# Layer 1 of a two-layer hybrid block: the S5 states, sample outputs, GELU argument and gate placed three steps later

## What was changed

In layer 1 alone (the second number of each pair) three steps are added to the places of s5_states (6 to 9), the matmuls s5_out_sample (7 to 10), s5_gelu_argument (8 to 11), GELU's sigmoid and the product behind it (9 to 12), and the gate's matmuls glu (10 to 13); the gate's sigmoids and the last product go from 11 to 15. The operations themselves stay the same.

```diff
-    _plan((14, 7)[_l], ("s5_out_sample",), layers=(_l,))
+    _plan((14, 10)[_l], ("s5_out_sample",), layers=(_l,))
...
-    _plan((18, 10)[_l], ("glu", 0), ("glu", 1), layers=(_l,))
+    _plan((18, 13)[_l], ("glu", 0), ("glu", 1), layers=(_l,))
...
-                if c == (17, 9)[l]:
+                if c == (17, 12)[l]:
                     act.wait_ge(gelarg_ready, l + 1)
                     act.activation(gel, gel, ACT.Sigmoid, scale=GELU_C1).then_inc(gel_ready, 1)
-                if c == (19, 11)[l]:
+                if c == (19, 15)[l]:
                     for m in range(2):
                         b, fu = got(l, ("glu", m))
                         act.activation(gel[:, m, :], b[:, 0:T], ACT.Sigmoid, bias=pv(l, "glu_b")[:, m:m + 1]).then_inc(gel_ready, 1)
...
-                if c == (14, 6)[l]:
+                if c == (14, 9)[l]:
                     s5_states(l)
-                if c == (16, 8)[l]:
+                if c == (16, 11)[l]:
                     s5_gelu_argument(l)
...
-                if c == (17, 9)[l]:
+                if c == (17, 12)[l]:
                     dve.wait_ge(gel_ready, 3 * l + 1)
                     put(tt(Y, Y, gel, ALU.mult), gelu_done)
...
-                if c == (19, 11)[l]:
+                if c == (19, 15)[l]:
                     dve.wait_ge(gel_ready, 3 * l + 3)
                     put(tt(Y, Y, gel, ALU.mult), glu_done)
```

## What the kernel has to compute

```python
proj = jnp.einsum('btd,de->bte', x, w_in)
# S5: complex diagonal state space model, one 64-dim state per 16-channel group
bu_re = jnp.einsum('btgc,gnc->btgn', uf, bb_re)
bu_im = jnp.einsum('btgc,gnc->btgn', uf, bb_im)
_, _, xr, xi = lax.associative_scan(_s5_combine, (ar, ai, bu_re, bu_im), axis=1)
y = (jnp.einsum('gcn,btgn->btgc', c_re.astype(f32), xr)
     - jnp.einsum('gcn,btgn->btgc', c_im.astype(f32), xi))
y = y.reshape(bsz, t, S5_WIDTH) + d * uf.reshape(bsz, t, S5_WIDTH)
return y, xr[:, -1].astype(x0_re.dtype), xi[:, -1].astype(x0_im.dtype)
...
y5 = jax.nn.gelu(y5)
y5 = y5 * jax.nn.sigmoid(y5 @ s5_glu_w + s5_glu_b)
mixed = jnp.concatenate([o_hg, o_rt, y5], axis=-1).astype(x.dtype) @ w_out
x = _layer_norm(ALPHA * x + mixed, ln1_w, ln1_b)
ff = jnp.square(jax.nn.relu(x @ w_up)) @ w_down
x = _layer_norm(ALPHA * x + ff, ln2_w, ln2_b)
```

## The kernel as it stood

| | us |
|---|---|
| median of 3 runs | 759.94 |
| lowest, highest | 757.15, 760.45 |
| the profiled execution | 761.0 |
| its span | 759.2 |

### Profiler output for the unedited kernel

The page is one execution under the profiler, slowest core; times in us unless marked ns, Lnnn a source line. Parts: engine busy times, 40 slices in busy tenths (PEclk is TensorE's granted clock), DMA queues, the critical chain, the costliest instruction groups (busy, mean ns, idle before and its releaser), DMA issues.

```text
span 759.2 us, 17333 instructions
## 1 busy us (share of the span) xinstructions
PE 720.5 (95%) x7150; PEld 660.5 (87%) x7150; DVE 531.9 (70%) x959; ACT 397.6 (52%) x756; POOL 43.2 (6%) x58
## 2 busy tenths in 40 slices
PE   5989899989999999999989899999999999999994
PEld 4877767869899999999979797877889999999993
DVE  7996874267787988875775977434779876555474
ACT  4514033355687666773458323243658865577342
POOL 5000012100000000000030001010000000000001
PEclk9999979999999999999989899999999999999998
DMA  8631212546365555564514312322636555555531
GB/s 340 213 111 36 83 56 92 183 154 196 127 201 173 170 192 186 175 193 148 189 57 140 97 47 85 129 91 86 220 114 198 186 172 189 175 191 174 189 112 58
DMA packets 30718, 112.50 MB, mean 148 GB/s; under 512 B 3536, under 2 KB 3744, under 8 KB 30256
## 3 DMA queue, kind: packets, MB, share of 16 engines
q1 hardware_dynamic: 28080, 100.78, 41.6%
q0 software_dynamic: 1984, 9.54, 3.3%
q10 hardware_dynamic: 576, 1.08, 0.4%
HBM read 107.20 MB, written 4.18 MB: 147 GB/s over the span
## 4 chain that ended last, share of the span: by engine, by line
PE 76%; DVE 7%; ACT 2%; issue 1%; DMA 1%; DVEq 0%; ACTq 0%
PE stream L1061 19%; PE stream L1062 18%; PE stream L1063 18%; PE stream L1036 10%; DVE w_low L1586 1%; DMA w_raw<-in_weights 1%; PE mix L768 1%; PE mix L801 1%; PE mix L691 1%; PE mix L841 1%; ACT w_high L1120 1%; PE mix L863 1%; PE mix L963 1%; PE mix L899 0%; PE mix L813 0%
## 5 line engine op out<-in xcount | busy, mean ns | idle before, releaser
L1586 DVE TENSOR_TENSOR w_low<-w_raw,w_high 128x1024 fp32r<-128x1024 f32 x153 | 187.3, 1224 | 101.9 <-ACT w_high L1120 100.7
L1120 ACT ACTIVATE w_high<-w_raw 128x1024 fp32r<-128x1024 f32 x153 | 161.9, 1058 | 142.4 <-PE stream L1063 128.6
L1061 PE MATMUL stream<-h_high,w_high 128*128 128x264 f32 x512 | 146.3, 286 | 0.0
L1063 PE MATMUL stream<-h_high,w_low 128*128 128x264 f32 x512 | 145.1, 283 | 0.0
L1062 PE MATMUL stream<-h_low,w_high 128*128 128x264 f32 x512 | 145.0, 283 | 0.0
L1036 PE MATMUL stream<-X,w_raw 128*128 128x264 f32 x528 | 132.7, 405 | 10.1 <-DMA w_raw<-in_weights 7.9
L1061 PE MATMUL stream<-a_high,w_high 128*128 128x264 f32 x456 | 134.7, 295 | 5.5 <-issue 2.9
L1062 PE MATMUL stream<-a_low,w_high 128*128 128x264 f32 x456 | 131.4, 288 | 0.0
L1063 PE MATMUL stream<-a_high,w_low 128*128 128x264 f32 x456 | 131.2, 288 | 0.0
L1036 PEld LDWEIGHTS stream<-X,w_raw 128*128 128x128 f32 x528 | 101.6, 198 | 33.1 <-DMA w_raw<-in_weights 8.3
L1061 PEld LDWEIGHTS stream<-h_high,w_high 128*128 128x128 f32 x512 | 96.4, 188 | 0.5 <-DVE h_low L2143 0.4
(11 more groups left out here) (387 smaller groups left out, 987.3 us busy)
## 6 DMA issues: line engine op xcount, KB each, us to landing
w_raw<-in_weights SPq DMA_DIRECT2D x190, 512.0 KB, 3.6
mats<-in_matrices POOLq DMA_DIRECT2D x2, 1024.0 KB, 5.6
S_hg<-in_state_hg POOLq DMA_DIRECT2D x2, 768.0 KB, 7.3
out_hg_s<-S_hg POOLq DMA_DIRECT2D x2, 768.0 KB, 3.7
consts<-in_constants POOLq DMA_DIRECT2D x1, 1499.5 KB, 9.6
X<-in_xT ACTq DMA_DIRECT2D x4, 264.0 KB, 4.9
out_y<-X SPq DMA_DIRECT2D x4, 264.0 KB, 2.1
S_rt<-in_state_rt POOLq DMA_DIRECT2D x2, 512.0 KB, 8.6
```

The costliest lines, as they stand in the source:

```text
L1061: pe.matmul(bnk[:, 0:width], wh, xh, start=(first and kk == 0), stop=False)
L1063: mm = pe.matmul(bnk[:, 0:width], wl, xh, start=False, stop=(last and kk == 7))
L1120: act.activation(w_high[:, n % SPLIT_SLOTS, :], w_raw[:, n % RAW_SLOTS, :], ACT.Copy).then_inc(high_ready, 1)
L1586: put(tt(w_low[:, n % SPLIT_SLOTS, :], w_raw[:, n % RAW_SLOTS, :], w_high[:, n % SPLIT_SLOTS, :].bitcast(F32), ALU.subtract), low_ready)
```

## Timing with the edit

Run time went up by 0.51%.

| | before | after |
|---|---|---|
| median us | 758.59 (20 runs) | 762.99 (20 runs) |
| lowest, highest us | 754.50, 763.26 | 757.88, 770.14 |
| ratio, 95% interval | | 1.0051 (1.0031 to 1.0071) |

The change makes the kernel slower by half a per cent, about 3.9 us. The medians in the table are 4.4 us apart; the ratio leaves out one slow run of the changed kernel, its highest (770.14 us). Beside the changed kernel, the kernel before was run again, so its median rests on more runs here than ahead of the prediction.

The account below looks back on a forecast made before the run. VectorE and TensorE were taken to pace each other; about -5.5 us won early is lost to PSUM bank waits, giving +2 us at equal clocks, plus +2 to +3 us for the clock: 764.0 us, range 758.8 to 768.8.

Parts of the forecast that it names:

- Main cause: Step 14: the second sample product inherits the gate's bank, freed only behind two copies and a sigmoid; +1.7 us.
- What the early steps win: Steps 7 and 8: moving the states away removes TensorE waits of 1.03 and 1.41 us and lower-clock time; about -5.5 us locally.
- The bank of the sample inputs, step 9: Step 9: level 1 inherits the S5 sample inputs' bank, which only the moved states free; about 2 us of stall.
- The merge that frees the banks of HGRN2's level 3, step 11: Step 11: sample transposes wait about 3 us for banks freed by VectorE's merge; TensorE starts step 12 some 1.8 us ahead.
- The gate's matmuls: At the start of step 12 TensorE still owes the gate's matmuls, 2 us, against its lead.
- The last product in step 15: Step 15: the last product adds 0.7 us to VectorE, of which 0.4 us is counted.
- The sum: Layer 1's local gains and new waits together: +2 us at equal clocks, before the clock's share.
- The clock: Step 11's 3 us stall should lower TensorE's clock again, outside VectorE's shadow: a further +2 to +3 us beyond what is saved.

## Looking back

### Why the prediction was right

The forecast was 764.0 us, 4.06 us above the 759.94 us known then; measured were 762.99 us and a ratio of 1.0051, 3.9 us. The interval of the ratio (1.0031 to 1.0071) holds 0.5%, so it is open on which side of that mark the loss lies. In what follows a step is one weight chunk with the small units behind it. The small units of TensorE take four PSUM banks in a fixed turn, and each waits until the unit four places ahead of it has been read.

- **Main cause.** In the changed kernel the second sample product of step 14 gets the PSUM bank in which the gate's result lies, and ScalarE reads that only in step 15, behind two copies. TensorE waits 1.93 us and in some executions runs what follows at the lower clock (6.21 us for the next chunk against 3.83). With the gate alone moved the kernel took 764.36 us (1.0062), as much as the changed kernel loses (1.0051 and 1.0061), and 758.42 us (0.9988) when its sigmoids went one step less far; the intervals don't touch. In the changed kernel itself, with only the gate's sigmoids put one step earlier, the ratio to the kernel before fell from 1.0061 to 1.0021. The prediction had this stall at 1.7 us, from the copies' 1.09 us and a sigmoid's 0.48 us.
- **What the early steps win.** It said that moving the states away from step 6 takes off two waits of 1.03 and 1.41 us (both stood in step 7) and a stretch at the lower clock put at 3 us, 5.5 us together. The waits were gone, and at the end of step 8's chunk TensorE stood 5.6 us ahead. The agreement is partly luck: about 0.5 us of the lead are the sample outputs' matmuls, which it then still owed, and step 8's chunk took 3.17 us in place of 5.30, which is 2.1 us for the clock.
- **The bank of the sample inputs, step 9.** About 2 us of stall was forecast; it was 1.64 us.
- **The merge that frees the banks of HGRN2's level 3, step 11.** About 3 us of stall was forecast, with the early gain down to 1.8 us at the start of step 12. The stall was 1.60 us in one profile, because the clock had already fallen in step 10, and 2.83 us in the other, where it had not. The lead at the start of step 12's chunk was 2.2 us in the first and 1.9 us in the second. That VectorE holds this point however early TensorE comes was shown by the kernel in which the bank of step 9 was freed early: the wait in step 11 grew to 3.52 us and the kernel took 766.34 us, 1.0095.
- **The gate's matmuls.** Counted at 2 us, owed from step 10 to step 13: 2.05 us.
- **The last product in step 15.** 0.4 us of its 0.7 were counted. The wait ahead of the key transposes of step 16 went from 0.39 to 1.01 us, so 0.6 us.
- **The sum.** Its terms at equal clocks, 1.8 us ahead, 2 us owed, 1.7 and 0.4 us, give 2.3 us and were called 2. With 2 to 3 us for the clock that is 4 to 5.3 us, and 764.0 us is the low end of it.
- **The clock: right in kind, wrong in place.** This is the step that missed. The prediction let it fall behind the stall of step 11, for 2 to 3 us beyond what is saved. In one profile it fell behind the stalls of steps 9 and 14. The first fall (1.5 us) was taken up by a shorter wait in step 11; the second cost some 3.3 us, 2.4 in the chunk and 0.9 in the sample product ahead of it. In another it fell behind the stall of step 11 and cost some 1.7 us, 1.1 of it in the chunk (4.79 us in place of 3.73). Without these 3.3 and 1.7 us, the 5.5 and 3.6 us that the two profiles of the changed kernel took more are 2.2 and 1.9, where 2 us at equal clocks were forecast. Which stall pays is not fixed by its length alone: the stall of 1.64 us in step 9 lowered the clock in one execution of the same program and not in the next. The Trainium skill's page "TensorE: Matmul & The Clock Gate", section "What's actually happening", says of the slow matmuls at a kernel's start that the same kernel shows a different number of them from run to run, because what the gate observes runs free of the kernel's own timing. In the middle of this kernel the traces show such a difference too (granted clock of the same chunk 0.58 and 1.00).

What stays open is the rest of about 0.2% when the step 14 stall is removed; the intervals of the two measurements (0.9992 to 1.0053, 0.9989 to 1.0054) don't settle whether it is there. The 0.6 us of the last product don't account for it: the kernel with the gate alone moved and its sigmoids early has them too and took 0.9988 of the kernel before. If the rest is there, it would come from the moved states, sample outputs and GELU argument in steps 9 to 12; that is argued and not shown, as no run has those moved without the gate. The two profiles of the kernel with the early sigmoids gave 125.12 and 125.98 us for the stretch in which the kernel before took 125.18.

### What to carry to other kernels

Where units take buffers in a fixed rotation, moving one of them changes which reader every later unit has to wait for: write down, for each unit behind the one moved, whose bank it gets and in which step that is read, on both sides of the move. The consumer has to be moved no further than the slot in which its bank is wanted again; here one step on an otherwise idle ScalarE was worth 3 to 6 us. And a wait taken away ahead of an engine that already sets the pace comes back at the next meeting point, longer (1.64 us taken away in step 9, 3.52 us in place of 1.60 or 2.83 in step 11). The Trainium skill's page "Perfetto Trace Analysis", section "Matmuls", advises rotating independent matmul groups through PSUM banks so that one group's evacuation overlaps the next one's matmuls; the traces agree only as long as the evacuation comes ahead of the bank's next turn (no stall in step 14 with the gate's sigmoids in that step, 1.93 us with them one step later).

### What the runs showed of the hardware

A stall of under 2 us can cost more than itself. In one execution 1.93 us of idling by TensorE was followed by a window at a granted clock of 0.50, and the sample product and the chunk behind it took 3.3 us longer; in another of the same program 1.92 us at the same place cost nothing more (3.83 us for the chunk, granted clock 1.00). Of the four profiles with this stall, 1.90 to 1.93 us long, three show a slow chunk behind it (6.21, 5.29 and 5.19 us). Of the four with the 1.64 us stall of step 9, two do (4.70 us in place of 3.17). So a single profile can give such a stall a price that is off by more than its own length: the stretch of the changed kernel was 130.69 us in one profile and 128.74 us in the other.
